# Leaving out the unread products ahead of the first dense product of each wide norm

**Profiler page.** One profiled execution on the slowest core, in us unless ns is written; L12 is line 12 of the kernel. 1 busy time (PEld: TensorE's weight loads), 2 busy tenths in 40 slices (PEclk: granted clock), 3 DMA queues, 4 the chain that ended last, 5 costly groups with the idle time before them and its releaser, 6 DMA issues. The chain is left out here.

```text
span 2725.6 us, 37049 instructions
## 1 busy us (share of the span) xinstructions
PE 2627.8 (96%) x15909; PEld 1883.7 (69%) x15909; DVE 943.1 (35%) x1506; ACT 661.2 (24%) x1134; POOL 254.7 (9%) x255
## 2 busy tenths in 40 slices
PE   7999899999999999999999999999999999999998
PEld 4756664444444444444488879999999887788887
DVE  5656631111112111112253445333224344533324
ACT  3326530000010000000222344222223234422221
POOL 2425110000000000000010800000000070000000
PEclk9989999999999999999999999999999999999999
DMA  7381058999999999999812204233232220423322
GB/s 283 107 298 53 1 195 377 429 428 429 428 428 429 428 429 428 428 428 428 286 33 63 70 1 126 82 88 105 76 92 64 63 70 1 124 84 95 108 74 74
DMA packets 241345, 561.04 MB, mean 206 GB/s; under 512 B 29801, under 2 KB 194035, under 8 KB 216140
## 3 DMA queue, kind: packets, MB, share of 16 engines
q1 hardware_dynamic: 236240, 548.48, 52.4%
q0 software_dynamic: 2080, 8.37, 0.9%
q10 hardware_dynamic: 2908, 2.47, 0.3%
HBM read 555.07 MB, written 4.23 MB: 205 GB/s over the span
## 5 line engine op out<-in xcount | busy, mean ns | idle before, releaser
L2287 PE MATMUL vpsum<-ring,arena 128*64 128x512 f32 x2048 | 444.7, 595 | 0.9 <-DVE arena L1622 0.9
L2287 PEld LDWEIGHTS vpsum<-ring,arena 128*64 128x64 f32 x2048 | 146.4, 137 | 290.7 <-issue 290.7
L2434 PE MATMUL apsum<-stream_r,wring_r 128*128 128x264 f32 (+1 forms) x2208 | 331.8, 309 | 0.0
L2434 PEld LDWEIGHTS apsum<-stream_r,wring_r 128*128 128x128 f32 x2208 | 303.3, 189 | 24.7 <-issue 3.4
L1697 DVE TENSOR_TENSOR wring_r<-wring,wring_r 128x2048 fp32r<-128x2048 f32 (+2 forms) x97 | 200.2, 2068 | 295.8 <-ACT wring_r L1106 295.7
L1106 ACT ACTIVATE wring_r<-wring 128x2048 fp32r<-128x2048 f32 (+3 forms) x100 | 172.7, 1729 | 484.0 <-DMA wring<-w_ffn 456.3
L2434 PE MATMUL vpsum<-stream_r,wring_r 128*128 128x264 f32 (+1 forms) x1728 | 271.5, 315 | 1.6 <-DVE body L1777 1.6
L2434 PE MATMUL vpsum<-work_r,wring_r 128*128 128x264 f32 (+1 forms) x1758 | 272.7, 316 | 0.0
L2304 PE MATMUL vpsum<-ring,arena 128*64 128x512 f32 x1024 | 244.2, 632 | 23.7 <-DMA ring<-w_down 23.6
L2434 PEld LDWEIGHTS vpsum<-work_r,wring_r 128*128 128x128 f32 x1758 | 247.2, 188 | 23.4 <-issue 1.7
L2434 PEld LDWEIGHTS vpsum<-stream_r,wring_r 128*128 128x128 f32 x1728 | 243.4, 188 | 23.6 <-DVE body L1777 2.0
(11 more groups left out here) (467 smaller groups left out, 3143.6 us busy)
## 6 DMA issues: line engine op xcount, KB each, us to landing
ring<-w_gate SPq DMA_DIRECT2D x64, 2048.0 KB, 20.6
ring<-w_up SPq DMA_DIRECT2D x64, 2048.0 KB, 14.4
ring<-w_down SPq DMA_DIRECT2D x64, 2048.0 KB, 18.5
wring<-w_ffn SPq DMA_DIRECT2D x88, 512.0 KB, 4.7
ring<-w_ada SPq DMA_DIRECT2D x12, 2048.0 KB, 15.2
wring<-w_ffn SPq DMA_DIRECT2D x32, 704.0 KB, 4.5
ring<-w_in SPq DMA_DIRECT2D x5, 2048.0 KB, 18.2
wring<-w_in SPq DMA_DIRECT2D x8, 1024.0 KB, 5.4
```

What stands on the lines that cost most here:

```text
L2287: last = pe.matmul(banks[g][CAP * blk:CAP * blk + CAP, :], xin[:, 2 * r + c, :], w[:, at:at + 512], start=r + c == 0, stop=r + c == 4)
L2434: last = pe.matmul(dst, w_[:, c, col:col + P], x_.bitcast(FR), start=c == opened and i == 0, stop=c == chunks - 1 and i == 2)
```

**Starting point.**

- time, median of 3: 2726.79 us (2725.57 to 2734.27)
- profiled execution: 2727.3 us, span 2725.6 us
- PE busy: 2627.8 us (96%)
- DVE busy: 943.1 us (35%)
- ACT busy: 661.2 us (24%)
- mean granted clock of PE: 0.975
- unread products: 56 matmuls, started 1373.5 to 2343.9 us

**Computes.**

```python
def layer_norm(x, g, b):
    mu = jnp.mean(xf, axis=-1, keepdims=True)
    var = jnp.mean(jnp.square(xf - mu), axis=-1, keepdims=True)
    y = (xf - mu) * lax.rsqrt(var + LN_EPS)
    return (y * g + b).astype(x.dtype)

def hybrid_layer(h, w_in, ...):
    proj = jnp.einsum('bld,de->ble', h, w_in)
    ...                                     # retention, pooling, forgetting attention -> mix
    mix = jnp.einsum('ble,ed->bld', mix, w_out)
    h = layer_norm(ALPHA * h + mix, ln1_g, ln1_b)
    a = jnp.einsum('bld,df->blf', h, w1)
    b = jnp.einsum('bld,df->blf', h, w3)
    y = jnp.einsum('blf,fd->bld', jax.nn.silu(a) * b, w2)
    return layer_norm(ALPHA * h + y, ln2_g, ln2_b)
```

**Modification.** The helper and its three calls (one ahead of the loop over the layers, two in it) are taken out. PE goes from the last turn of the statistics straight to the waits of the first dense product. All that is computed into the result stays the same.

```diff
-            def keep_clock_until_normed(l, n, stage):
-
-                b = VL.layer(l).claim(pe, vpair, v_freed, stage, 0)
-                pe.wait_ge(w_low, LU * l + n + 1)
-                for c in range(14):
-                    pe.matmul(b[:, 0, :], ident_r[:].bitcast(FR), unit_part(l, n, True)[:, 0:512].bitcast(FR), start=True, stop=True)
-
             pe.wait_ge(v_freed, VE.count("meta"))
             banks = first_moments(AE, "E", X0, x0sq, 0, embedded)
             last_moments(AE, "E", banks, X0, x0sq, 0, embedded)
             pe.wait_ge(mask_done, 2)
-            keep_clock_until_normed(0, 0, "rawk")
...
                 last_moments(ALl, 0, banks, X, xsq, norm_index(l, 0), lambda c: pe.wait_ge(v_freed, VLl.count("op", c)), end)
-                keep_clock_until_normed(l, FFN_U[0], "fu0")
...
                 if not end:
                     last_moments(ALl, 1, banks, X, xsq, norm_index(l, 1), lambda c: pe.wait_ge(v_freed, VLl.count("dn1", c)), False)
-                    keep_clock_until_normed(l + 1, 0, "rawk")
```

**After the run.** New time over old: 1.0033, so close to no change.

| | before | after |
|---|---|---|
| median | 2728.57 us (2723.90 to 2734.27, 20 executions) | 2738.74 us (2727.37 to 2746.66, 20 executions) |
| ratio | | 1.0033, 95% interval 1.0023 to 1.0043 |
| profiled span | 2725.6 us | 2739.2 us |
| mean granted clock, profiled | 0.975 | 0.967 |

The kernel is slower: by the ratio 0.33%, some 9 us, by the difference of the two medians 10.2 us. The forecast was +5.3 us and at most 2737 us, counted from the 2726.79 us that three executions had given; the median of 20 lies 1.8 us above that.

A forecast was written before the change was run, and what follows sets the result against it. PE was taken to bound the kernel where the change acts; 6.8 us lost to half clock less 1.5 us given back made +5.3 us, so 2732 us, range 2727 to 2737.

The forecast's parts named there:

- PE can't move until the first chunk is normalised: At each norm, DVE and ACT set when the chunk is ready; nearly all removed products, 4.57 us in the first, lie under that wait.
- Removal gives back 1.5 us: At the four norms, PE starts the first dense product sooner without the removed products: 0.1 to 0.6 us each, 1.5 us over four.
- After the idle time the dense product runs 2 to 5 us at half clock: At each norm's first dense product, half clock costs half its duration: 1 to 2.5 us, mean 1.7, 6.8 us over four.
- What is lost at the norms is carried to the end: After the norms PE hardly waits, so the whole +5.3 us reaches the kernel's end, 2732 us.
- The starting point: The time of the kernel before from which the forecast counted its +5.3 us: 2726.79 us, from three executions.
- The way to the other side: At the norms, the clock recovers within a microsecond of dense work, losing 0.5 us or less each; kernel ends near 2726 us.

**Why the prediction was wrong.**

The forecast was +5.3 us, to 2732 us and at most 2737; measured were 2738.74 us against 2728.57, ratio 1.0033 (1.0023 to 1.0043). The direction was right and so was the mechanism at the norms. The sum lacked a term: it held the clock's cost at the four norms and nothing for the clock elsewhere.

**The main cause of the outcome** is TensorE's clock. At four norms the first dense product now starts at 1.2 GHz and stays there for 3.9 to 5.8 us; in the first norm its first 24 products take 5.19 us where they took 2.99. With the unread products left out in the middle norms alone, exactly those two norms lost time (1.74 and 1.81 us); left out ahead of the layers alone, exactly the other two (2.12 and 1.81). With all out the four lost 6.96 us in one profiled execution and 6.94 in another. That the clock and not the idle wait does it is shown by one-column products put in place of the dense ones: PE was busy without a gap, the clock stayed at 0.50, and the same 24 products took 5.39 us. The rest of the loss, about 4 us in the mean, lies outside the norms and goes with clock time too; why it belongs to the change is open.

Point by point:

- *PE can't move until the first chunk is normalised, so the removed products lie under a wait.* Right. In their place stand four waits of up to 4.4 us, 16.8 us in all.
- *Removal gives back 1.5 us, the time by which the unread products outlasted the wait.* Nearly right. From the chunk's readiness to its first use it was 0.16, 0.77, 0.22 and 0.52 us before, and about 0.15 in each norm after: 1.1 us came back.
- *After the idle time the dense product runs 2 to 5 us at half clock, costing 1 to 2.5 us per norm, mean 1.7, so 6.8 us.* The mechanism was right, the size low. The stretches were 4.9, 5.1, 5.8 and 3.9 us, at the upper end and beyond it, and half of their sum of 19.7 is 9.9 us. Less the 1.1 us given back that is 8.8 us, of which 7.0 show in the net lengths of the norms. In the second norm the small statistics products had run at half clock before (20 records in 4.42 us, 2.48 after), and the way from the first statistic to the ready chunk was 8.1 us before and 7.1 after, which hides another 1 us; 0.8 us stay unaccounted for. The estimate had taken the rises from the kernel before (2.3 us after the unread products began) nearly as they were, though there other products ran just ahead of them; without these the rise came about twice as late. Still, 7.0 us net in place of 5.3 alone would have put the kernel at 2728.57 + 7.0 = 2735.6 us, within the range. The Trainium skill, page "TensorE: Matmul & The Clock Gate", section Terms, puts the penalty at the time at half clock, which it calls cold, times one half; the trace nearly agrees: 4.9 us cold in the first norm would cost 2.45 us, and its first 24 products took 2.2 us longer.
- *What is lost at the norms is carried to the end, and nothing else changes.* The first half is right: both feed-forward parts are as long as before to 0.01 us. The second half is the step that failed. What the clock does elsewhere was put at nothing without a reason, and this is the largest part of the miss. Over 32 executions of the new kernel and 67 of the old the mean difference is 10.8 us (2.4 either way), while the norms explain 7.0 us, the same in both profiled executions. The other 4 us arise elsewhere. In the profiled executions the only other part of the second block that lost was the mixer of layer 1, 10 us in two of two, with about 31 us at half clock in place of 7. (By the first 20 executions of each alone, 9.0 us with 3.2 either way, the excess over the norms would not be clear of noise.)
- *The starting point* was a median of three, 2726.79 us; with 20 executions it is 2728.57, so 1.8 us of the distance from 2732 to 2738.74 belong to no step of the reasoning. On the first start the measured 10.2 us would have ended at 2737.0, the edge of the range.
- *Those 4 us* are only partly understood. The kernel before can suffer the same fall: with 4 unread products added behind the first dense product of layer 1, and full clock in the dense products of all norms, one profiled execution had a mixer 9.9 us longer, yet the mean over 12 executions rose by only 1.6 us (3.7 either way). The new kernel's executions form two groups, 15 around 2732.9 us and 17 around 2744.2, and both profiled ones lie in the slower group, so the 10 us are probably lost in some executions and not in others. That missing unread products make this more frequent would fit the mean; why they should is open. Twelve unread products behind the slow start of layer 1's first dense product, 2.6 us of work meant to shift the mixer back, left it 7.2 us longer than before and the kernel at 2742.6 us. Neither the timing of the mixer alone nor a low clock just ahead of it accounts for all the runs. What would tell is several profiles of each kernel, faster and slower executions both; here the kernel before has one profile and the new kernel two, both slow.
- *The way to the other side, a clock that recovers within a microsecond*, did not come about in any of the four norms.

The Trainium skill, page "TensorE: Matmul & The Clock Gate", section "What's actually happening", says that the same kernel has more or fewer products at the low clock from run to run, by the phase of the activity monitor when the kernel starts. Executions of the new kernel did scatter by some 20 us (2727.4 to 2747.5 us) with their time at half clock; that the phase is the reason no run here shows, nor does it say by itself which kernel is hit more.

**What to carry to other kernels.**

Work that nobody reads can pay if it is dense, fills a wait in which PE would be idle anyway, and ends about when the wait does: here 14 products per norm outlasted it by at most 0.6 us and kept 0.7 to 2.4 us net away from each norm. To estimate what its absence costs, take the length of the stretch that the following dense work would spend at half clock, times one half, and lean to the long side: here 3.9 to 5.8 us each, where 2 to 5 had been expected. Where a difference is a few tenths of a per cent and comes from the clock, compare the time at half clock over many executions, and leave room in the range for stages that the change doesn't touch: a pair of traces showed 10 us in such a stage, and the mean was about 4.

**What the runs showed of the hardware beyond the expected.**

- One-column products keep PE busy in the profile but did not bring its clock up: 76 records in 16.35 us without a gap, clock 0.50 throughout, and another 5 us of dense work until it rose.
- The clock fell in a stretch without any idle time of PE. In the mixer of layer 1 ten microseconds at 100% busy had a mean clock of 0.59; it fell amid small retention products (16 rows by 96 columns), and the 28 records of one head took 6.83 us where those of the kernel before took 4.02 at full clock:

```profile
2159.46 4.02 PE L2536 MATMUL apsum<-body 16*128 16x96 f32 x28
```

```profile
2161.30 6.83 PE L2528 MATMUL apsum<-body 16*128 16x96 f32 x28
```

- The span moved by 0.42 to 0.45 us for each us at half clock over the executions of one kernel, and by 0.41 to 0.42 in the mixer of layer 1 over the profiled ones: near one half and below it. Why it is below is not shown.
